# Expert weights loaded in runs of 16 KB per partition, and the token gather turned round

**Profile.** The page is one execution under the profiler, slowest core; times in us unless marked ns, Lnnn a source line. Parts: engine busy times, 40 slices in busy tenths (PEclk is TensorE's granted clock), DMA queues, the critical chain, the costliest instruction groups (busy, mean ns, idle before and its releaser), DMA issues.

```text
span 2409.6 us, 24440 instructions
## 1 busy us (share of the span) xinstructions
PE 2250.0 (93%) x9961; PEld 1052.8 (44%) x9961; DVE 449.6 (19%) x1042; ACT 291.0 (12%) x460; POOL 30.8 (1%) x49
## 2 busy tenths in 40 slices
PE   8997899999999999999999789999999999999997
PEld 6654444333335444445455444444333333333333
DVE  0124211110112401001043231111111111111112
ACT  1321000000001022210023100000000000000000
POOL 1000000000000000000000000000000000000000
PEclk9968699999999999999999869999999999999999
DMA  9484299999999322123331329999999999999996
GB/s 338 170 325 191 112 406 410 410 409 410 409 410 368 105 94 81 48 105 127 122 140 42 114 104 400 410 410 410 410 410 410 410 410 410 410 410 410 410 410 255
DMA packets 198661, 713.11 MB, mean 296 GB/s; under 512 B 6027, under 2 KB 8304, under 8 KB 198208
## 3 DMA queue, kind: packets, MB, share of 16 engines
q1 hardware_dynamic: 196704, 707.20, 74.8%
q0 software_dynamic: 1920, 5.40, 0.7%
HBM read 711.52 MB, written 1.06 MB: 296 GB/s over the span
## 4 chain that ended last, share of the span: by engine, by line
issue 44%; PE 43%; DMA 6%; SPq 3%; DVE 3%; ACT 1%; DVEq 0%; POOL 0%; ACTq 0%; POOLq 0%
PE bank L391 14%; PE bank L684 8%; PE bank L409 6%; DMA ring<-in_w_up 5%; PE bank L379 4%; SPq L982 3%; PE bank L668 2%; PE bank L793 1%; PE bank L465 1%; PE bank L691 1%; ACT pool L1085 1%; PE bank L914 1%; DMA ring<-in_ada_w 1%; PE bank L783 1%; PE bank L863 1%
## 5 line engine op out<-in xcount | busy, mean ns | idle before, releaser
L684 PE MATMUL bank<-ring,pool 128*64 128x512 f32 x4608 | 1023.7, 597 | 63.3 <-DMA ring<-in_exp_w_gu 29.3
L684 PEld LDWEIGHTS bank<-ring,pool 128*64 128x64 f32 x4608 | 319.1, 137 | 722.6 <-issue 605.8
L391 PE MATMUL bank<-ring,pool 128*128 128x512 f32 (+2 forms) x800 | 331.9, 575 | 5.4 <-DVE pool L1758 3.8
L391 PEld LDWEIGHTS bank<-ring,pool 128*128 128x128 f32 x800 | 151.8, 190 | 180.1 <-issue 166.3
L668 PEld LDWEIGHTS bank<-pool 128*128 128x128 f32 x1600 | 188.9, 197 | 41.0 <-issue 37.9
L668 PE MATMUL bank<-pool 128*128 128x64 f32 x1600 | 195.9, 282 | 3.0 <-DVE pool L1682 3.0
L409 PE MATMUL bank<-ring,pool 128*128 128x512 f32 x320 | 142.6, 607 | 10.2 <-ACTq L1087 5.0
L1199 ACT ACTIVATE pool<-bank 128x512 f32<-128x512 f32 x48 | 28.7, 597 | 1015.8 <-PE bank L684 1015.8
L1085 ACT ACTIVATE pool<-bank 128x512 f32<-128x512 f32 (+1 forms) x121 | 70.4, 582 | 468.4 <-PE bank L391 175.2
L691 PE MATMUL bank<-pool,junk 64*128 64x512 f32 x400 | 99.4, 615 | 1.2 <-DVE junk L1734 1.2
L409 PEld LDWEIGHTS bank<-ring,pool 128*128 128x128 f32 x320 | 61.9, 195 | 88.1 <-issue 76.6
(11 more groups left out here) (319 smaller groups left out, 1133.3 us busy)
## 6 DMA issues: line engine op xcount, KB each, us to landing
ring<-in_exp_w_gu SPq DMA_DIRECT2D x128, 2048.0 KB, 23.5
ring<-in_exp_w_down SPq DMA_DIRECT2D x64, 2048.0 KB, 20.4
ring<-in_w_gate SPq DMA_DIRECT2D x32, 2048.0 KB, 22.7
ring<-in_w_up SPq DMA_DIRECT2D x32, 2048.0 KB, 23.7
ring<-in_w_down SPq DMA_DIRECT2D x32, 2048.0 KB, 21.4
ring<-in_w_in SPq DMA_DIRECT2D x22, 2048.0 KB, 14.2
ring<-in_ada_w SPq DMA_DIRECT2D x12, 2048.0 KB, 11.3
ring<-in_w_out SPq DMA_DIRECT2D x4, 2048.0 KB, 15.5
```

What stands on the lines that cost most here:

```text
L391: i = mm(ps[:, 0:width], src[:, k, t * P:(t + 1) * P], w[:, k, 0:width], start=(k == 0), stop=(k == w.shape[1] - 1))
L684: i = mm(dst[half[f], :], chunks[kk], weights[j][:, k, f * 512:(f + 1) * 512], start=(kk == 0 and not biased), stop=(kk == KC - 1))
```

**Starting point.**

| | before |
|---|---|
| time, median of 3 | 2411.22 us (2408.09 to 2413.09) |
| profiled execution: its time / its span | 2411.44 us / 2409.6 us |
| TensorE (PE) busy | 2250.0 us, 93% |
| VectorE / ScalarE busy | 449.6 us / 291.0 us |
| weight and other transfers of SyncE's queue | 196704 packets, 707.20 MB |
| whole span, mean transfer rate | 296 GB/s |

**Task.**

```python
# first block: for every expert e
h = jax.nn.silu(t @ w_gate[e]) * (t @ w_up[e])
y = y + gate_dense[:, e:e + 1].astype(t.dtype) * (h @ w_down[e])
...
# second block: for every block xb of tokens of expert e
gu = xb @ w_gu[e] + b_gu[e]
gate, up = gu[:, :D_FF_EXPERT_2], gu[:, D_FF_EXPERT_2:]
gate = jnp.minimum(gate, SWIGLU_LIMIT)
up = jnp.clip(up, -SWIGLU_LIMIT, SWIGLU_LIMIT)
glu = gate * jax.nn.sigmoid(SWIGLU_ALPHA * gate)
return ((up + 1.0) * glu) @ w_down[e] + b_down[e]
```

**Change tried.** An expert's weight pieces are cut so that each partition reads 4 (in m2's gate and up: 2) whole neighbouring rows, which lie together in memory: one run of 16 KB in place of four of 4 KB. Row number and partition are therefore paired otherwise ("weight order"), and tokens and hidden rows are put into the same order. A piece of m2's gate and up now holds both halves of its rows, so `G` and `U` are both complete after the fourth piece. The gather has the one-hot block stationary and streams the token rows; ScalarE copies the rows from PSUM in weight order, and TensorE turns them by four transposes after those of the hidden rows. One semaphore counts used pieces instead of six.

```diff
--- before.py
+++ after.py
@@ -187,12 +187,13 @@
 
 
         y_rows2 = B(2).rearrange("p (t d) -> p t d", t=TC)
-        xgT = B(3, 512).rearrange("p (k s) -> p k s", k=KC)
+        xgT = B(3, 512)
         hidT = B(3, 512, 512)
         act_g = B(3, 512, 1024)
         pick = B(3, 128, 1536).rearrange("p (t s) -> p t s", t=TC)
         pick_g = B(3, 256, 1664).rearrange("p (t f s) -> p t f s", t=TC, f=2)
         y_slot, hid, up_1, gate_1 = (B(4, 512, 512 * i) for i in range(4))
+        xg_rows = B(5, 512)
         put = junk[:, 0:T]
         lgT = junk[:, 0:T]
         this_expert = junk[0:E2, T:T + CAP]
@@ -285,11 +286,14 @@
         def moe_units(m, e):
 
             if m == "m1":
-                cut = [(w, 0) for w in (a["w_gate"][0], a["w_up"][0], a["w_down"][0])]
+                cut = [(w, 512, i) for w in (a["w_gate"][0], a["w_up"][0], a["w_down"][0]) for i in range(2)]
             else:
-                cut = [(a["exp_w_gu_2"][0], 0), (a["exp_w_gu_2"][0], FF), (a["exp_w_down_2"][0], 0)]
-            return [w[bass.ds(e, 1), 512 * i:512 * i + 512, lo:lo + 1024].rearrange("o (k p) f -> p (o k) f", p=P)
-                    for w, lo in cut for i in range(2)]
+                cut = [(a["exp_w_gu_2"][0], 256, i) for i in range(4)]
+                cut += [(a["exp_w_down_2"][0], 512, i) for i in range(2)]
+            return [w[bass.ds(e, 1), n * i:n * i + n, :].rearrange("o (p k) f -> p (o k) f", p=P) for w, n, i in cut]
+
+        def moe_slot(m, j):
+            return part(m, j, 2, 2048) if m == "m2" and j < 4 else part(m, j, 4, 1024)
 
         MOE = {"m1": (E1, NB1), "m2": (E2, NB2)}
         FIRST_SLOT = {"a": 0, "m1": len(units_a), "b": len(units_a), "m2": len(units_a) + len(units_b)}
@@ -658,15 +662,19 @@
                 pe.wait_ge(*stage(f"{m}_table"))
                 n = pe.value_load(table[0:1, NB2:NB2 + 1], min_val=1, max_val=MOE[m][1] - 1)
                 full = [S(f"{m}_full{j}") for j in range(SLOTS)]
-                free = [S(f"{m}_free{j}") for j in range(SLOTS)]
-                weights = [part(m, j, 4, 1024) for j in range(SLOTS)]
+                weights = [moe_slot(m, j) for j in range(SLOTS)]
                 half = [slice(f * CAP, (f + 1) * CAP) for f in range(2)]
 
                 def gather():
-                    for k in range(KC):
-                        for t in range(TC):
-                            i = mm(XG[:, k * CAP:(k + 1) * CAP], src[:, t, k * P:(k + 1) * P], pick[:, t, :],
-                                   start=(t == 0), stop=(t == TC - 1))
+
+                    for t in range(TC):
+                        for f in range(2):
+                            i = mm(XG[half[f], :], pick[:, t, :], src[:, t, f * 512:(f + 1) * 512], start=(t == 0), stop=(t == TC - 1))
+                    i.then_inc(S(f"{m}_rowed"), 1)
+
+                def turn_gathered():
+                    for c in range(4):
+                        i = tp(XG[:, c * P:(c + 1) * P], xg_rows[:, c * P:(c + 1) * P], ident)
                     i.then_inc(S(f"{m}_gathered"), 1)
 
                 def biases():
@@ -676,14 +684,24 @@
                             i = mm(dst[half[f], :], this_expert, bgu_rows[:, at:at + 512], start=True, stop=False)
                     i.then_inc(S(f"{m}_biased"), 1)
 
-                def product(dst, chunks, j, biased=False):
+                def product(dst, chunks, j):
 
                     for k in range(4):
                         kk = 4 * (j % 2) + k
                         for f in range(2):
                             i = mm(dst[half[f], :], chunks[kk], weights[j][:, k, f * 512:(f + 1) * 512],
-                                   start=(kk == 0 and not biased), stop=(kk == KC - 1))
-                    i.then_inc(free[j], 1)
+                                   start=(kk == 0), stop=(kk == KC - 1))
+                    i.then_inc(S(f"{m}_used"), 1)
+
+                def both_products(chunks, j):
+
+                    for w, dst in ((0, G), (1, U)):
+                        for k in range(2):
+                            for f in range(2):
+                                at = w * FF + f * 512
+                                i = mm(dst[half[f], :], chunks[2 * j + k], weights[j][:, k, at:at + 512],
+                                       start=False, stop=(j == 3 and k == 1))
+                    i.then_inc(S(f"{m}_used"), 1)
 
                 def scatter(last=False):
                     for t in range(TC):
@@ -695,27 +713,27 @@
                     if not last:
                         i.then_inc(S(f"{m}_scattered"), 1)
 
-                token_chunks = [xgT[:, k, :] for k in range(KC)]
-
-                hid_chunks = [hidT[:, c * P + f * CAP:c * P + (f + 1) * CAP] for f in range(2) for c in range(4)]
+                token_chunks, hid_chunks = ([w[:, c * P + f * CAP:c * P + (f + 1) * CAP] for f in range(2) for c in range(4)]
+                                            for w in (xgT, hidT))
                 biased = m == "m2"
 
-                for j in range(SLOTS):
-                    pe.nop().then_inc(free[j], 1)
+                pe.nop().then_inc(S(f"{m}_used"), SLOTS)
                 pe.nop().then_inc(S(f"{m}_put_ps"), 1)
                 pe.wait_ge(S(f"{m}_pick"), 1)
                 gather()
                 if biased:
                     pe.wait_ge(S("m2_expert"), 1)
                     biases()
+                pe.wait_ge(S(f"{m}_rows"), 1)
+                turn_gathered()
                 with pe.Fori(0, n) as i:
                     pe.wait_ge(S(f"{m}_xgT"), i + 1)
-                    for j in (0, 1):
+                    for j in range(4):
                         pe.wait_ge(full[j], 16 * i + 16)
-                        product(G, token_chunks, j, biased)
-                    for j in (2, 3):
-                        pe.wait_ge(full[j], 16 * i + 16)
-                        product(U, token_chunks, j, biased)
+                        if biased:
+                            both_products(token_chunks, j)
+                        else:
+                            product((G, U)[j // 2], token_chunks, j)
 
                     pe.wait_ge(S(f"{m}_y_slot"), i + 1)
                     pe.wait_ge(S(f"{m}_put"), i + 1)
@@ -727,6 +745,8 @@
                     for c in range(4):
                         ins = tp(DN[:, c * P:(c + 1) * P], hid[:, c * P:(c + 1) * P], ident)
                     ins.then_inc(S(f"{m}_turned"), 1)
+                    pe.wait_ge(S(f"{m}_rows"), i + 2)
+                    turn_gathered()
                     if biased:
                         pe.wait_ge(S("m2_expert"), i + 2)
                         biases()
@@ -972,15 +992,15 @@
                 E, NB = MOE[m]
                 for j, src in enumerate(moe_units(m, 0)):
                     sp.wait_ge(*unit_done[before_, len(units) - SLOTS + j])
-                    sp.dma_start(part(m, j, 4, 1024), src).then_inc(S(f"{m}_full{j}"), 16)
+                    sp.dma_start(moe_slot(m, j), src).then_inc(S(f"{m}_full{j}"), 16)
                 sp.wait_ge(*stage(f"{m}_table"))
                 n = sp.value_load(table[0:1, NB2:NB2 + 1], min_val=1, max_val=NB - 1)
                 with sp.Fori(1, n) as i:
                     e = sp.value_load(table[0:1, bass.ds(i, 1)], min_val=0, max_val=E - 1)
                     for j, src in enumerate(moe_units(m, e)):
-                        sp.wait_ge(S(f"{m}_free{j}"), i + 1)
-                        sp.dma_start(part(m, j, 4, 1024), src).then_inc(S(f"{m}_full{j}"), 16)
-                return [(S(f"{m}_free{j}"), n + 1) for j in range(SLOTS)]
+                        sp.wait_ge(S(f"{m}_used"), SLOTS * i + j + 1)
+                        sp.dma_start(moe_slot(m, j), src).then_inc(S(f"{m}_full{j}"), 16)
+                return [(S(f"{m}_used"), SLOTS * n + j + 1) for j in range(SLOTS)]
 
 
             sp.dma_start(cst[:, 0:P], consts[:, 0:P]).then_inc(S("ld_ident"), 16)
@@ -1182,19 +1202,32 @@
 
             def moe(m):
 
-                _, G, _, DN = banks[0:4]
+                XG, G, _, DN = banks[0:4]
+                if m == "m1":
+                    lined, natural = (w.rearrange(o, c=4) for w, o in ((xg_rows, "p (c q) -> p q c"), (XG[:, :], "p (q c) -> p q c")))
+                else:
+                    lined, natural = (w.rearrange(o, j=2, c=2) for w, o in ((xg_rows, "p (j c q) -> p j q c"),
+                                                                            (XG[:, :], "p (j q c) -> p j q c")))
+
+                def rows_out():
+                    af(lined, natural, ACT.Copy).then_inc(S(f"{m}_rows"), 1)
+
                 act.wait_ge(*stage(f"{m}_table"))
                 n = act.value_load(table[0:1, NB2:NB2 + 1], min_val=1, max_val=MOE[m][1] - 1)
+                act.wait_ge(S(f"{m}_rowed"), 1)
+                rows_out()
                 with act.Fori(0, n) as i:
                     if m == "m1":
-                        act.wait_ge(S(f"{m}_free1"), i + 2)
```

(32 more changed lines are left out.)

**Outcome.** The kernel now needs 2.3% less time.

The kernel after takes 2354.63 us (median of 4, 2353.07 to 2359.47) against 2409.8 us beside it: ratio 0.9773, 95% interval 0.9754 to 0.9792, so 55 us less. The profiled execution was the longest of the four, 2359.47 us, with a span of 2357.7 us.

A forecast was written before the change was run, and what follows sets the result against it. The prediction took the stream of expert weights to bound both expert stages. From 2409.8 us, 63 us less for faster transfers, with 4 us taken back for jitter, gave 2352 us, range 2336 to 2378.

The forecast's parts named there:

- The price of a run: Both expert stages' weight transfers: 75.2 ns per 2 KB plus about 9.5 ns a run, so 16 KB runs reach 429 GB/s.
- The 63 us: Saturated stretches of both expert stages: faster weight transfers save 63 us in all.
- 1.37 us on each of 46 blocks: Saturated stretches of both expert stages: a block's transfer falls from 30.7 to 29.3 us, over about 46 blocks' worth.
- TensorE in the second stage: Second expert stage: TensorE's work falls from 29.7 to about 29.0 us a block, just under the transfers.
- 1.25 us for the gather: TensorE's gather in each block: 3.79 us now, turned round 1.25 us shorter.
- 0.5 us of waiting for the new copy: Each block, between gather and turns: the copy, only partly covered by the hidden turns, adds 0.5 us of TensorE waiting.
- 4 us in all for jitter: Whole kernel: a few microseconds of the saving taken back, as TensorE's and the transfers' limits lie so close.
- The 29.7: Second expert stage before the change: TensorE's own work a block, about 29.7 us, after 0.94 us of waits.
- What it said of the activation: Second expert stage: gate and up finish together, but scatter and gather, some 4 us, should cover the activation.
- The feared way to slower: Weight transfers: runs 16 KB apart stream at only 387 GB/s, block 32.5 us, kernel about 2495 us; slower given 0.07.

**Why the prediction was right, and where its sum was not.**

**The main cause is the transfer rate.** Both expert stages were paced by the stream of weights, 30.72 us a block at 410 GB/s. With runs of 16 KB the stream moves 429 GB/s, and blocks paced by it take 29.37 us. With only the longer runs (the old gather, fed in m1 with token rows put in order once) the kernel took 2366.3 us, 44 us less than before, and the two loops over the blocks were 47.0 us shorter; with both parts of the change they were 47.1 us shorter. With only the turned gather, on runs of 4 KB, they were 1.7 us shorter, and the kernel took 2399.6 us. The two parts alone, 44 and 10 us, add up to nearly the 55 us of both.

**The shorter gather is still needed to get all of it in m2.** With the old gather on the longer runs TensorE was busy for all of a stretch of 650 us in m2, and its own 29.41 us ended each block, not the transfers; m2's loop was 27.9 us shorter than before. With the turned gather, and m2's bias products moved so that nothing holds TensorE up, it was 42.3 us shorter. So 14.4 us hang on both parts together; some 6 us of them are the price of that gather's columns lying 2 floats apart, by the 29.21 us that TensorE took for a block before (an estimate). The change as made, 25.9 us in m2, does not get them, for the reason below, and that is why the two parts seem simply to add up.

**The price of a run held.** The prediction took two stretches of the kernel before, 2 KB runs at 387 GB/s and 4 KB runs at 410, read from them 75.2 ns for each 2 KB and 9.5 ns for each run on one of 16 engines, and carried that to 16 KB: 429 GB/s and 29.3 us a block. Measured were 429 GB/s and 29.37 us. With gate and up at 8 KB, m1's blocks took 29.67 us, where the same two figures put 0.30 us on top of 29.37: the lengths from 2 to 16 KB fit one cost per run, with no jump between 4 and 16 KB. Without a cost per run the two figures would give 16 x 2048 bytes / 75.2 ns, 436 GB/s. The Trainium skill's page "DMA: Bandwidth & Descriptors", section "Where 436 GB/s comes from", states a ceiling of 435 GB/s at the ports into SBUF; the trace agrees, since its limit by that sum is 436 and no stretch of 300 us or more went past 429.

**The 63 us were there, and the change as made does not get them all.** The prediction put 1.37 us on each of 46 blocks. With m2's bias products moved ahead of the turns, which takes TensorE's wait away, the two loops are 21.1 and 42.3 us shorter than before, 63.4 us together, and the kernel takes 2338.8 us. As made, the change gets 47.1 us in them.

**The step that was mis-sized is TensorE in the second stage.** The prediction took TensorE's own work as 29.7 us a block, took off 1.25 us for the gather, put on 0.5 us of waiting for the new copy and came to 29.0 us, just under the transfers, with 4 us in all for jitter. The 29.7 was too high: it spread 20 waits over 27 blocks, but some seven of those still ran from the ring's stock, at 29.21 us. The wait is 0.57 us and TensorE's own block after is 28.73 us, so the sum was about right all the same. But in 14 of m2's 32 blocks the granted clock of TensorE falls to 1.2 GHz for some 3.4 us behind that wait, and the weight products there take 8.78 instead of 7.09 us. Those blocks take 30.4 us, the average is 29.5 us, and TensorE, not the weights, paces m2.

**The drops cost some 16 us.** With the biases moved into the wait, wait and drops are both gone and the kernel is 16 us faster; with gate and up in runs of 8 KB, which in m2 leave the copy contiguous (0.60 instead of 1.06 us), both are gone too, and the one execution of that kernel is 7 us faster even though its transfers are slower. In m2 no run has the wait without the drops. But blocks of 28.73 us would lie under the transfers' 29.37, so we put nearly all of the 16 us down to the drops; that share is an estimate.

**That the number came out, 2352 against 2354.6 us, is partly luck.** The forecast was 59 us less, 63 for the transfers with 4 taken back. The loops gave 16 us less than 63. The prediction gave nothing for the time outside the loops, and there the profiled execution saved 4.8 us. A stage's first gather, which nothing hides, is shorter when turned round (3.68 against 7.09 us in m1), and from it to the first scatter m1 takes 20.2 us instead of 23.4 and m2 24.7 instead of 27.4. That makes 52 us in the profiled execution, which was the longest of four; the median is 55 us below before, and where it gained the other 3 us no trace shows.

**What it said of the activation held.** The prediction expected the scatter and the gather, some 4 us, to cover the activation in m2 although gate and up now end together. They do: they take 1.99 and 1.94 us, and TensorE turns the hidden rows right behind them without waiting.

**The feared way to slower did not come, another lay beside it.** The prediction feared that runs 16 KB apart in memory would stream at 387 GB/s, no better than runs of 2 KB; they streamed at 429. But the old gather on the new order, with stationary columns 4 floats apart in m1 and 2 in m2, made the kernel slower: 2455.6 us, ratio 1.019. In m1 the turned gather is one way to have the longer runs without that price; putting the token rows in order once, ahead of the stage, is another, with a loop 19.1 us shorter than before against 21.2.

What stays open: what in m2 makes the clock fall. The same 0.57 us wait stands in the other 18 blocks of m2, where no drop follows, and in m1's blocks, with the weight products right behind it instead of the bias products, and m1's clock stayed at 1.00; so it did before the change, with a 0.94 us wait for VectorE at that place in m1. In the run with columns 4 apart the clock fell in m1 at the end of a gather of 7.73 us, with no idle time ahead of it. So such a wait alone is neither enough nor needed; that removing it removes the drop in m2 is all that was shown.

**What to carry to other kernels.**

Where a trace has saturated stretches at two run lengths, solve them for time per byte and time per run: here that priced a third length to within 0.2%. When the bound engine gets faster, ask at once what the next engine does in that stretch at its worst, not on average: a 0.57 us wait cost three times itself in the blocks where the clock fell behind it, and moving independent work into the wait gave 16 us. When two runs take the same time, look at who paces each: here two kernels agreed to 0.1 us in their loops, in m2 one held up by a longer gather and the other by drops of the clock. A new order of rows is paid for somewhere, in a strided copy or in strided stationary loads, so measure which of them is off the path.

**What the hardware showed that was not expected.**

- Stationary loads with columns 4 floats (16 bytes) apart took 329 ns against 192 ns contiguous, and the gather 7.73 against 3.79 us, its last 1.9 us at half the clock; with columns 2 apart loads took 195 ns and the gather 3.98 us. The Trainium skill's page "SBUF — State Buffer", section "Door 1: The DMA port swizzle (why `[64,N]` ≈ `[32,N]`)", states that SBUF is read in lines of 16 bytes and wants at least two accesses in a line for full speed. The trace agrees: with two floats of a line the loads are 2% slower and the gather 5%, with one the loads take 1.7 times as long.
- ScalarE's copy of 512 floats a partition from PSUM took 0.60 us in natural order and 1.06 us when it wrote them in weight order.
- TensorE's granted clock fell to 1.2 GHz in 14 of m2's 32 blocks behind a 0.57 us wait, for about 3.4 us, while waits of up to 1.3 us for transfers and of 0.94 us for VectorE in the kernel before were followed by no drop.
- A kernel with slower transfers (424 against 429 GB/s in m1) was 7 us faster, in one execution: its copy in m2 was contiguous, and TensorE did not wait for it.
